# A four-layer network on one core: who frees the weight slots in the first mixer and in the last two layers

### Which function is being tuned?

```python
def nsa_ssd_mixer(h, ...):                 # first mixer
    proj = h @ w_in                        # queries, keys, values, gates, z, xbc, dt
    ...
    return jnp.concatenate([o_a, o_b], -1) @ w_out

def hybrid_layer(h, pos, norm_g, w_in, ...):   # the last two layers
    u = rms_norm(h, norm_g)
    proj = jnp.einsum('bld,dp->blp', u, w_in)
    dq, dk, dv, dz, fq, fk, fv, fz, f_logit = jnp.split(proj, split_points, axis=-1)
    ...                                    # rope, softmax attention, forget-gate bias
    mixed = jnp.concatenate([o_a * jax.nn.silu(dz), o_b * jax.nn.silu(fz)], axis=-1)
    return h + jnp.einsum('blm,md->bld', mixed, w_out)
```

### What was edited?

The drains that raise `slot_used` in the first mixer and in the hybrid layers are taken out. In their place the first matmul of the next slot's first tile raises it; since TensorE works in order, the slot before it has been read by then. The last slot of each of these stages is released by the first matmul of the output product. The order of the matmuls and the number of raises stay as they are, and the drain at the end of `product_pe` stays.

```diff
--- before.py
+++ after.py
@@ -576,6 +576,8 @@
                 for t in tiles if k < late else tiles[:-1]:
                     for h in range(2):
                         m = row(t, k, h)
+                        if k == 0 and t == tiles[0] and h == 0:
+                            m.then_inc(slot_used, 1)
                         if k == nk - 1 and (t < T or h == 1):
                             m.then_inc(y_done, 1)
                 if k < late and k % 2 == 1:
@@ -1039,14 +1041,22 @@
                     pe.wait_ge(mf_taken, TURN[f] - 2)
                 return m_bank(TURN[f])
 
-            def feature_tile(f, w, c0):
-                group(tile_turn(f)[:, 0:S], [(w[:, k, c0:c0 + P], hk(k)) for k in range(KD)]).then_inc(mf_ready, 1)
-
-            def token_tile(f, w, c0, width):
+            def feature_tile(f, w, c0, frees):
+                b = tile_turn(f)
+                for k in range(KD):
+                    m = nc.tensor.matmul(b[:, 0:S], w[:, k, c0:c0 + P], hk(k), start=(k == 0), stop=(k == KD - 1))
+                    if k == 0 and frees:
+                        m.then_inc(slot_used, 1)
+                m.then_inc(mf_ready, 1)
+
+            def token_tile(f, w, c0, width, frees):
                 b = tile_turn(f)
                 for t in range(T):
-                    m = group(b[:, t * width:(t + 1) * width],
-                              [(hT[:, k, META + t * P:META + (t + 1) * P], w[:, k, c0:c0 + width]) for k in range(KD)])
+                    for k in range(KD):
+                        m = nc.tensor.matmul(b[:, t * width:(t + 1) * width], hT[:, k, META + t * P:META + (t + 1) * P],
+                                             w[:, k, c0:c0 + width], start=(k == 0), stop=(k == KD - 1))
+                        if t == 0 and k == 0 and frees:
+                            m.then_inc(slot_used, 1)
                 m.then_inc(mf_ready, 1)
 
             def turn_d():
@@ -1075,9 +1085,10 @@
                             need_h(pe, pe_t, t, k // 4)
                         m = nc.tensor.matmul(m_bank(e + 1)[:, t * P:(t + 1) * P], w[:, k, e % 2 * P:(e % 2 + 1) * P],
                                              hT[:, k, META + t * P:META + (t + 1) * P], start=(k == 0), stop=(k == KD - 1))
+                        if t == 1 and e == 2 and k == 0:
+                            m.then_inc(slot_used, 1)
                     if t == 1 and e % 2 == 1:
                         m.then_inc(mf_ready, 2)
-                        pe.drain().then_inc(slot_used, 1)
             s += 2
             rotate(ROT[2])
             done = {3, 5, 7, 9, 10}
@@ -1087,13 +1098,12 @@
                 if e - 1 in done:
                     take_slot(pe, s)
                 if f[0] in ("vs", "vw"):
-                    token_tile(f, slot8(s), P, P)
+                    token_tile(f, slot8(s), P, P, e - 1 in done)
                 elif f[0] == "gl":
-                    token_tile(f, slot8(s), 0, 40)
+                    token_tile(f, slot8(s), 0, 40, e - 1 in done)
                 else:
-                    feature_tile(f, slot8(s), f[1] % 2 * P)
+                    feature_tile(f, slot8(s), f[1] % 2 * P, e - 1 in done)
                 if e in done:
-                    pe.drain().then_inc(slot_used, 1)
                     s += 1
                 if e in ROT:
                     rotate(ROT[e])
@@ -1104,17 +1114,17 @@
                 for hs in (slice(0, 64), slice(64, P)):
                     m = nc.tensor.matmul(ps[hs, 6, 0:30], w1[hs, l, :], blk[hs, l, :, :], start=(l == 0), stop=(l == 31),
                                          skip_group_check=True)
+                    if l == 0 and hs.start == 0:
+                        m.then_inc(slot_used, 1)
             m.then_inc(cid_ready, 1)
-            pe.drain().then_inc(slot_used, 1)
             s += 1
 
             for p in range(STEPS):
                 f = TILES[len(EARLY) + p]
                 if p % 2 == 0:
                     take_slot(pe, s)
-                feature_tile(f, slot8(s), (p % 2) * P)
+                feature_tile(f, slot8(s), (p % 2) * P, p % 2 == 0)
                 if p % 2 == 1:
-                    pe.drain().then_inc(slot_used, 1)
                     s += 1
                 if p == 1:
                     pe.wait_ge(cid_done, 1)
@@ -2373,10 +2383,10 @@
                         if p == 0 and k % 4 == 0:
                             need_h(pe, pe_t, t, k // 4)
                         m = nc.tensor.matmul(ps[:, p, fc], w[:, k, (p % 2) * P:(p % 2 + 1) * P], hT[:, k, fc], start=(k == 0), stop=(k == KD - 1))
+                        if t == 1 and p == 2 and k == 0:
+                            m.then_inc(slot_used, 1)
                     if t == 1:
                         m.then_inc(f_ready, 1)
-                        if p % 2 == 1:
-                            pe.drain().then_inc(slot_used, 1)
             s += 2
 
             for p in range(len(FT)):
@@ -2385,16 +2395,22 @@
                         take_slot(pe, s)
                     raw_n[FT[p]] = n = f_turn() if p >= 6 else pe_f()
                     fc = f_cols(layer, FT[p][0])
-                    group(f_bank(n)[:, fc], [(slot8(s)[:, k, (p % 2) * P:(p % 2 + 1) * P], hT[:, k, fc]) for k in range(KD)])\
-                        .then_inc(f_ready, 1)
+                    for k in range(KD):
+                        m = nc.tensor.matmul(f_bank(n)[:, fc], slot8(s)[:, k, (p % 2) * P:(p % 2 + 1) * P], hT[:, k, fc],
+                                             start=(k == 0), stop=(k == KD - 1))
+                        if k == 0 and p % 2 == 0:
+                            m.then_inc(slot_used, 1)
+                    m.then_inc(f_ready, 1)
                     if p % 2 == 1:
-                        pe.drain().then_inc(slot_used, 1)
                         s += 1
                 if p == 11:
                     take_slot(pe, s)
                     x_turn()
-                    group(ps[0:8, 7, 0:L2], [(slot8(s, 8)[:, k, :], hT[:, k, :]) for k in range(KD)]).then_inc(x_ready, 1)
-                    pe.drain().then_inc(slot_used, 1)
+                    for k in range(KD):
+                        m = nc.tensor.matmul(ps[0:8, 7, 0:L2], slot8(s, 8)[:, k, :], hT[:, k, :], start=(k == 0), stop=(k == KD - 1))
+                        if k == 0:
+                            m.then_inc(slot_used, 1)
+                    m.then_inc(x_ready, 1)
                     s += 1
                 kind, i = FT[p - 1] if p > 0 else ("", 0)
                 if kind in ("dv", "fv"):
```

### What does the profiler show before the change?

The page is one execution under the profiler, slowest core; times in us unless marked ns, Lnnn a source line. Parts: engine busy times, 40 slices in busy tenths (PEclk is TensorE's granted clock), DMA queues, the critical chain, the costliest instruction groups (busy, mean ns, idle before and its releaser), DMA issues.

```text
span 1804.1 us, 26232 instructions
## 1 busy us (share of the span) xinstructions
PE 1721.6 (95%) x10726; PEld 1333.4 (74%) x10726; DVE 996.2 (55%) x2042; ACT 424.1 (24%) x1078; POOL 126.7 (7%) x160
## 2 busy tenths in 40 slices
PE   7999998999999999999888999999999999999998
PEld 6997487776699848996366768699946677566774
DVE  3668434744456746668457746456663454424453
ACT  1000113533200102000136312310002254222531
POOL 0200000000000001000102221000002210012100
PEclk9999998999999999999999959999999999999999
DMA  7766744122455454454423300245467763467720
GB/s 237 217 201 230 169 98 137 48 70 81 129 165 177 175 187 136 148 184 178 160 82 108 130 26 1 84 150 183 149 186 132 122 121 94 94 89 128 133 98 24
DMA packets 196861, 237.24 MB, mean 132 GB/s; under 512 B 28164, under 2 KB 177112, under 8 KB 196488
## 3 DMA queue, kind: packets, MB, share of 16 engines
q1 hardware_dynamic: 191872, 224.97, 45.4%
q0 software_dynamic: 4240, 9.57, 1.6%
q10 hardware_dynamic: 632, 1.04, 0.2%
HBM read 232.30 MB, written 1.07 MB: 129 GB/s over the span
## 4 chain that ended last, share of the span: by engine, by line
PE 86%; DVE 6%; ACT 3%; issue 2%; DMA 1%; ACTq 0%; POOL 0%; POOLq 0%; DVEq 0%
PE ps L628 28%; PE ps L276 21%; PE ps L696 10%; PE ps L569 6%; PE ps L647 3%; PE ps L727 3%; PE ps L1861 2%; PE ps L1696 1%; PE ps L2375 1%; DMA arena<-arena 1%; PE ps L2419 1%; PE ps L2431 1%; PE ps L1076 1%; PE ps L2450 1%; PE ps L338 1%
## 5 line engine op out<-in xcount | busy, mean ns | idle before, releaser
L276 PE MATMUL ps<-hT,ring 128*128 128x272 f32 (+2 forms) x1312 | 319.9, 399 | 1.0 <-issue 0.8
L276 PEld LDWEIGHTS ps<-hT,ring 128*128 128x128 f32 (+1 forms) x1312 | 247.7, 193 | 54.1 <-issue 7.2
L628 PE MATMUL ps<-arena 128*128 128x128 f32 x1920 | 220.9, 275 | 0.0
L628 PEld LDWEIGHTS ps<-arena 128*128 128x128 f32 x1920 | 217.6, 192 | 0.0
L628 PE MATMUL ps<-hT,ring 128*128 128x128 f32 x1280 | 162.6, 275 | 0.0
L628 PEld LDWEIGHTS ps<-hT,ring 128*128 128x128 f32 x1280 | 152.6, 192 | 0.0
L696 PE MATMUL ps<-ring,arena 128*128 128x512 f32 x232 | 116.5, 592 | 0.0
L829 DVE TENSOR_TENSOR arena<-arena,ps 128x256 f32<-128x256 f32 x40 | 16.8, 421 | 165.0 <-ACT arena L762 165.0
L764 ACT ACTIVATE arena<-arena 128x512 f32<-128x512 f32 x40 | 25.2, 630 | 281.6 <-DVE arena L845 281.6
L569 PE MATMUL ps<-ring,arena 128*128 128x512 f32 (+1 forms) x192 | 87.1, 608 | 4.2 <-DVE more L1483 3.5
L561 POOL TENSOR_TENSOR arena<-arena,gains 128x512 f32<-128x512 f32 x16 | 20.3, 1271 | 992.4 <-DVE arena L499 992.4
(11 more groups left out here) (454 smaller groups left out, 2667.8 us busy)
## 6 DMA issues: line engine op xcount, KB each, us to landing
ring<-in_ffn_w_gate SPq DMA_DIRECT2D x44, 1024.0 KB, 5.4
ring<-in_ffn_w_up SPq DMA_DIRECT2D x44, 1024.0 KB, 5.7
ring<-in_ffn_w_down SPq DMA_DIRECT2D x44, 1024.0 KB, 4.9
ring<-in_w_in SPq DMA_DIRECT2D x32, 1024.0 KB, 10.2
ring<-in_ab_w_in SPq DMA_DIRECT2D x12, 1024.0 KB, 5.3
ring<-in_w_out SPq DMA_DIRECT2D x8, 1024.0 KB, 4.9
ring<-in_ab_w_out SPq DMA_DIRECT2D x6, 1024.0 KB, 5.1
ring<-in_c_w_k SPq DMA_DIRECT2D x4, 1024.0 KB, 5.2
```

What stands on the lines that cost most here:

```text
L276: last = nc.tensor.matmul(o, l, r, start=(i == 0), stop=(i == len(pairs) - 1))
L628: m = nc.tensor.matmul(o, left[:, k, :], right[:, k, :], start=(k == 0), stop=(k == 3))
```

### How long did it take before?

| | |
|---|---|
| time, 3 runs | 1805.26 us median (1798.68 to 1830.03) |
| profiled execution | 1806.13 us, span 1804.1 us |
| granted TensorE clock, mean | 0.973 |
| TensorE matmuls busy | 1721.6 us (95%), 10726 instructions |
| VectorE busy | 996.2 us (55%) |
| ScalarE busy | 424.1 us (24%) |
| chain that ended last | TensorE 86%, VectorE 6%, ScalarE 3%, issue 2%, DMA 1% |
| weight loads | 225 MB on the hardware queue, 129 GB/s of HBM reads over the span |

### What was predicted before the run?

TensorE was taken to bound the kernel, busy 1721.6 of 1804.1 us. Of 51 removed drains (22 us), 13 and 3 were taken off, leaving 35 x 0.43 = 15 us: 1790 us predicted, range 1780 to 1800.

### What happened to the run time?

Run time stayed within half a per cent, down by 0.49%.

The changed kernel took 1795.18 us as the median of 20 runs, the kernel before, run beside it, 1806.08 us (20 runs). The ratio is 0.9951, with a 95% interval of 0.9933 to 0.9968: 9 us faster, where the sum of the prediction had 15. A second set of runs on another occasion gave 0.9947 (0.9928 to 0.9967).

A forecast was written before the change was run, and what follows sets the result against it.

The forecast's parts named there:

- the sum of the prediction: Whole kernel: of 51 removed drains, 13 in the last layers and 3 in the mixer taken off; 35 x 0.43 = 15 us gained.
- What one drain costs: TensorE behind a tile of 16 matmuls: next start at 3.98 us with a drain, 3.55 without, so about 0.43 us each.
- The mixer: First mixer: 17 drains go, 3 taken off for its VectorE tail and short waits at 311 and 315 us.
- The hybrid layers: Last two layers: 17 drains go in each, 6 or 7 per layer bring nothing because TensorE then waits for other chains.
- The 13 hidden drains: Last two layers: drains ahead of TensorE's waits for rotated tiles (2.54 us idle) and forget-gate bias (0.17 us), giving nothing back.
- The later release: Weight-load ring: slots come free with the next tile's first matmul; ring runs some 50 us ahead, so a microsecond costs nothing.
- the strongest way to the other side: Late slots let loads bunch with rotation copies or arrive late; TensorE stops 5 to 10 us in three places, about 1815 us.

### Why was the prediction right, and where its sum was wrong?

**The main cause.** The kernel is faster because TensorE no longer drains its queue behind every second projection tile. With the 51 drains put back and the later release of the slots kept, it took 1806.5 us on average, 1.0001 times the kernel before (0.9982 to 1.0020), where the whole change took 0.9951 times as much. By the traces 9.0 us come from the mixer and roughly 2.9 from the hybrid layers, and 1.5 are lost in the unchanged stretch between them. At an equal granted clock the second set of the whole change is 12 us faster than the kernel before, run beside it. 1.5 us of that go back through a lower mean clock (0.9722 against 0.9732), and in the first set, at 0.9702, more.

**The time** was predicted as 1790 us, from 1780 to 1800, and came out at 1795.2 us, inside the range. The gain was 9 us of the 15 in the sum. That it came so near is in part luck: the mixer brought 9.0 us where the sum had 6, and the hybrid layers 2.9 where it had 9.

**What one drain costs** was put at 0.43 us, as the difference from start to start of the same instructions, not as the 0.26 us of idle time that the profile shows. The way of pricing held, and the size was a little high. In one trace five drains fewer gave 2.0 us, 0.39 each. In the hybrid layers without their copies by DMA the 34 drains gave 11.3 us, 0.33 each, and not 14.6: a drain cost 0.42 us ahead of a transpose, mostly 0.33 ahead of a score matmul, and nothing ahead of the second layer's output product, where TensorE waits 0.75 us for ScalarE anyway. The Trainium skill bears on why the idle time alone is too small a price: in "Perfetto Trace Analysis", section "Tensor Engine Instruction (MATMUL, LD_WEIGHTS)", the end of a TensorE instruction is estimated by the profiler from its size and the SBUF delay, not observed. The trace agrees in this: the starts moved by 0.42 us (3.98 to 3.56), more than the gap that was shown.

**The mixer** was to give 14 of its 17 drains, 6 us. The four traces with the changed mixer average 198.2 us against 207.2 in the four with the old one, 9.0 us less. Two of the four gave 6.6 and 6.9 us (200.8 and 200.3 against 207.2 us), close to the sum. The other two (195.2 and 196.6 us) also ran at full clock through a stretch in which all other traces fell to half. Whether the change helps to that, or these two executions were lucky, four traces can't say. Part of it was lost again: in the stretch between the mixer's output product and the first hybrid layer, whose code is unchanged, three of the four took 944.5 us instead of 942.5, with 67 us at half clock instead of 58. So the drains there were sized about right, and the clock wasn't in the sum at all.

**The hybrid layers** are the step that failed. The prediction took off 13 of 34 drains for those ahead of the waits for the rotated tiles and the forget-gate bias, and left 21 x 0.43 = 9 us. The traces show 2.9 us. The 13 hidden drains were no bad guess: at 0.43 us each they are 5.6 us of longer waiting, and TensorE waited 5.5 us longer there, 13.2 us on average in three traces without drains against 7.7 us in three with them. Two other terms were wrong. The clock was put at nothing: behind the longer waits TensorE ran longer at 1.2 GHz, 17.0 against 10.2 us, which cost 3.4 us. And the 34 drains were worth 11.3 us where nothing is waited for, with the copies left out, and not 14.6. 11.3 less 5.5 and 3.4 is 2.4, near the 2.9. Of the growth of the waits about half is steady, 1.5 and 1.2 us at the rotated tiles of the two layers. The rest is nearly all at the bias, where two copies take a time that varies with and without the change, so that part may be chance.

**The later release** was said to cost nothing, as the ring of six slots runs far ahead. Right: with the release alone moved the ratio was 1.0001, the loads' waits for slots in the hybrid layers and the mixer stayed at about 270 and 150 us, and TensorE never waited for a weight load, not even for the mixer's last slot, which is now held through its tail. So the strongest way to the other side, late or bunched loads at 1815 us, did not happen.

**What stays open.** The change in the mixer alone gave 0.9990 (0.9973 to 1.0006) and that in the hybrid layers alone 0.9993 (0.9964 to 1.0023). Their sum is 3 us, the whole is 9; the intervals just allow it, and at an equal clock the parts give 6.0 and 4.6 us, each against the kernel before run beside it, and the whole 12.3. Why the mean clock is lower with either part alone (0.9710 and 0.9707 against 0.9735 and 0.9732), and why the unchanged stretch between them loses 2 us, was not isolated. The two bias copies took between 14.2 and 22.9 us over the traces, with and without the change, and whether weight loads in flight make that difference was not tried.

### What carries over to other kernels?

A drain of TensorE's queue used only to release a buffer can be replaced by a release on the next matmul that no longer needs the buffer; here it was worth 0.3 to 0.4 us each where TensorE is the limit, and with a full ring of slots the later release was free. Where TensorE waits for a chain of copies, count the drains between the chain's start and the wait as lost, and then also the longer half-clock stretch behind the longer wait. When a gain is under 1%, compare stages over several traces and times beside their clocks: one trace of each kernel had the hybrid layers 2 us slower with the change, and three of each had them 3 us faster.

### What did the runs show of the hardware?

A stretch of the mixer has two lengths, and no wait of TensorE in or just ahead of it decides which one comes. In the first trace of the whole change TensorE's 128 matmuls of 64x30 took 7.04 us, and the projections behind them 8.60:

```profile
269.68 7.04 PE L1115 MATMUL ps<-arena,ring 64*64 64x30 f32 x128
276.64 8.60 PE L1047 MATMUL ps<-hT,ring 128*128 128x256 f32 x32
```

In the second trace of the same kernel they took 3.92 and 7.17:

```profile
271.03 3.92 PE L1115 MATMUL ps<-arena,ring 64*64 64x30 f32 x128
274.88 7.17 PE L1047 MATMUL ps<-hT,ring 128*128 128x256 f32 x32
```

The windows from 268 to 281 us show TensorE busy throughout in both, as it is from 240 us on, at a granted clock of 0.61 in the first trace and of 1.00 in the second:

```profile
268.00:281.00 13.00, 13.00 (x154) 11.75 (x154) 1.35 (x5) 3.83 (x8) 0.00 (x0) 0.61 0.60 186
```

```profile
268.00:281.00 13.00, 13.00 (x182) 11.93 (x182) 3.19 (x9) 4.80 (x12) 0.00 (x0) 1.00 0.80 244
```

The dip was in all four traces with drains in the mixer and in two of the four without. The Trainium skill, "TensorE: Matmul & The Clock Gate", section "What's actually happening", has the gate look at activity in a free-running window, so that the same kernel shows different numbers of slow matmuls from run to run; these two traces agree in that the same kernel shows either, with 4.6 us between them. What makes the clock fall here with TensorE busy, no run isolates. The dip may also be part of why the kernel without copies stayed at a clock of 0.977 in four executions of the old mixer and ran from 0.966 to 0.980 in four of the changed one; only one execution of each was traced.
